# RWKV scan with outputs in a PSUM bank of their own, sums of decays and transposed keys moved in TensorE's order, and half of the inverse's loads on ScalarE's queue

**Profile.** How to read it: one execution, slowest core, us unless ns; L and a number is a source line. 1 busy time by engine, 2 the same in 40 slices (tenths; PEclk the granted TensorE clock), 3 DMA queues, 4 the chain that set the end, 5 groups by cost and what they waited for, 6 DMA issues and landing times.

```text
span 3816.4 us, 56694 instructions
## 1 busy us (share of the span) xinstructions
PE 3333.0 (87%) x24667; PEld 2751.8 (72%) x24667; DVE 2303.4 (60%) x3149; ACT 988.7 (26%) x1464; POOL 416.9 (11%) x218
## 2 busy tenths in 40 slices
PE   7988797578887699999999887995888979999997
PEld 5777685367776377888888676783667768888885
DVE  5768475367775444444444565995555656666666
ACT  4543142121110222111111343112445311121122
POOL 2510053000000400000000122220000101111110
PEclk9998798589998699999999998997999989999998
DMA  4400254112111211111111212104000111111111
GB/s 135 131 28 10 67 165 129 35 31 36 29 36 44 94 66 28 50 50 50 50 50 50 77 39 72 45 28 96 1 1 3 54 57 49 45 56 45 46 54 61
DMA packets 261824, 209.29 MB, mean 55 GB/s; under 512 B 87001, under 2 KB 223976, under 8 KB 260936
## 3 DMA queue, kind: packets, MB, share of 16 engines
q1 hardware_dynamic: 247751, 180.50, 16.1%
q10 hardware_dynamic: 13824, 25.17, 2.1%
HBM read 172.84 MB, written 30.95 MB: 53 GB/s over the span
## 4 chain that ended last, share of the span: by engine, by line
PE 70%; DVE 17%; ACT 6%; DMA 2%; POOL 2%; SPq 2%; issue 2%; DVEq 0%; ACTq 0%; POOLq 0%
PE ps L1922 22%; PE ps L1937 15%; PE ps L1785 5%; PE ps L614 4%; PE ps L615 4%; PE ps L616 4%; PE ps L2599 2%; PE ps L1359 2%; PE ps L2577 2%; DVE s_Z L1528 2%; DVE s_tmp L1527 2%; DVE Yc L2506 2%; PE ps L669 1%; PE ps L2587 1%; SPq L1333 1%
## 5 line engine op out<-in xcount | busy, mean ns | idle before, releaser
L2895 DVE TENSOR_TENSOR H<-H,ps 128x1024 f32<-128x1024 f32 x256 | 312.6, 1221 | 182.5 <-PE ps L1937 175.7
L2087 DVE TENSOR_TENSOR fsum<-fsum,ps 128x1024 f32<-128x1024 f32 x168 | 205.1, 1221 | 311.6 <-PE ps L1937 309.4
L1937 PE MATMUL ps<-dh,hh 128*128 128x512 f32 x864 | 340.3, 394 | 17.9 <-DVE hl L1902 13.2
L1937 PE MATMUL ps<-dl,hh 128*128 128x512 f32 x864 | 338.9, 392 | 0.0
L1937 PE MATMUL ps<-dh,hl 128*128 128x512 f32 x864 | 338.9, 392 | 0.0
L1922 PE MATMUL ps<-hn_h,uh 128*128 128x512 f32 x704 | 275.6, 392 | 7.0 <-DVE ul L1626 4.6
L1922 PE MATMUL ps<-hn_l,uh 128*128 128x512 f32 x704 | 274.9, 391 | 0.0
L1922 PE MATMUL ps<-hn_h,ul 128*128 128x512 f32 x704 | 274.8, 390 | 0.0
L1922 PE MATMUL ps<-hx_h,uh 128*128 128x512 f32 x512 | 201.2, 393 | 7.8 <-DVE hx_l L1902 5.3
L1937 PEld LDWEIGHTS ps<-dh,hh 128*128 128x128 f32 x864 | 163.9, 190 | 55.9 <-DVE hl L1902 14.4
L1922 PE MATMUL ps<-hx_l,uh 128*128 128x512 f32 x512 | 201.1, 393 | 0.0
(11 more groups left out here) (473 smaller groups left out, 7734.2 us busy)
## 6 DMA issues: line engine op xcount, KB each, us to landing
aw<-in_w_ada_dram ACTq DMA_DIRECT2D x96, 256.0 KB, 2.9
uw<-in_w_mlp_dram SPq DMA_DIRECT2D x32, 512.0 KB, 4.2
dw<-in_w_mlp_dram SPq DMA_DIRECT2D x32, 512.0 KB, 5.2
uw<-in_ffn_gate_dram SPq DMA_DIRECT2D x22, 512.0 KB, 4.0
uw<-in_ffn_up_dram SPq DMA_DIRECT2D x22, 512.0 KB, 5.3
dw<-in_ffn_down_dram SPq DMA_DIRECT2D x22, 512.0 KB, 6.0
cw<-in_w_in_dram SPq DMA_DIRECT2D x20, 512.0 KB, 3.9
o_w<-in_w_out_dram SPq DMA_DIRECT2D x16, 512.0 KB, 13.5
```

What stands on the lines that cost most here:

```text
L1937: mm = pe.e.matmul(ps[:, 2 * pair + hf, :], v[s][:, blk(t)], w[:, half(hf)], start=(m == 0), stop=(m == 2))
L2087: return dve.c.tensor_tensor(f, f, new, ALU.add) if g else dve.c.tensor_copy(f, new)
L2895: return dve.c.tensor_tensor(h, h, self.ps[:, 4 + 2 * (t % 2):6 + 2 * (t % 2), :], ALU.add)
```

**Starting point.**

| What | Value |
|---|---|
| Median of 3 runs | 3825.01 us (3813.8 to 3825.13) |
| The profiled execution: its own time | 3817.68 us |
| The profiled execution: its span | 3816.4 us |
| Busy over the span: PE, DVE, ACT | 3333.0, 2303.4, 988.7 us |
| The scan, 780 to 1225 us of the span: PE, DVE, ACT busy | 352.79, 309.84, 64.89 us |
| 900 to 1190 us of the span: PE, DVE, ACT busy | 233.23, 209.51, 41.83 us |
| Granted TensorE clock from 900 to 1190 us | 0.94 |
| A load of `sig` (512 KB), issue to landing | 4.2 us |
| A load of `ZZ` (16 KB), issue to landing, median | 1.8 us |

**Reference program.**

```python
def rwkv7_scan(r, decay, k, v, kk, b, reverse):
    B, T, H, N = r.shape
    xs = tuple(jnp.moveaxis(t, 1, 0) for t in (r, decay, k, v, kk, b))

    def step(S, inp):
        r_t, w_t, k_t, v_t, kk_t, b_t = inp
        sa = jnp.einsum('bhij,bhj->bhi', S, -kk_t)
        S = (S * w_t[:, :, None, :] + sa[..., None] * b_t[:, :, None, :]
             + v_t[..., None] * k_t[:, :, None, :])
        return S, jnp.einsum('bhij,bhj->bhi', S, r_t)

    S0 = jnp.zeros((B, H, N, N), r.dtype)
    _, y = lax.scan(step, S0, xs, reverse=reverse)
    return jnp.moveaxis(y, 0, 1)
```

**Modification.** The outputs `yy` go to bank 2 of each direction, in place of bank 3, which the state's update uses, and TensorE no longer waits for that update ahead of them. The sums of decays move from between `l4` and `p5` to ahead of `p4`. The turned keys `tr` move from ahead of `p4` to between `p4` and `l4`; `p4` and the two levels change places among banks 0 and 1. Four of the eight loads of `ZZ` are issued by ScalarE, under a counter of their own.

```diff
@@ -224,6 +224,7 @@
         self.t_k, self.t_r = ([self.transfer(f"{n}{k}") for k in range(8)] for n in ("t_k", "t_r"))
         self.t_b = [self.transfer(f"t_b{k}") for k in range(4)]
         self.t_lat = [self.transfer(f"t_lat{k}") for k in range(2)]
+        self.t_zb = self.transfer("t_zb")
         self.t_x = [self.transfer(f"t_x{k}") for k in range(3)]
         self.t_a = [self.transfer(f"t_a{k}") for k in range(4)]
         self.t_w = [self.transfer(f"t_w{n}") for n in range(2)]
@@ -1338,9 +1339,7 @@
             sp.wait_ge(self.t_z["out", n])
             if n >= 2:
                 sp.wait_ge(pe["l4", n - 2, 1], dve["zz", n - 2, 1])
-            for k in range(8):
-                sp.e.dma_start(self.ZZ[n % 2][16 * k:16 * k + 16, :, :, :, 16 * (k % 4):16 * (k % 4) + 16].rearrange("i x d w c -> i (x d w) c"),
-                               zd[n % 2, k].rearrange("x d w i c -> i (x d w) c")).then_inc(*self.t_z.one("in", n))
+            self.inverse_back(sp, self.t_z, n, range(0, 8, 2))
         self.meet(sp, "rwkv_scan")
 
     def hb(self, d, b, at=0):
@@ -1390,8 +1389,8 @@
                     pe.wait_ge(dve["scaled", u, d])
                     if u % 2 and (u + 3) // 2 < NBLK:
                         pe.wait_ge(act["Ei", (u + 3) // 2, d])
-                    elif u:
-                        pe.wait_ge(act["U", u - 1, d])
+                    if u:
+                        pe.wait_ge(act["U", u - 1, d], dve["y", u - 1, d])
                     self.heads_pe(d, 2, CH, 0, ((lambda l, H: MM[H, l, 0, :], v), (lambda l, H: AR[H, l, 0, :], lambda l, H: S[H, l, :])), "rh", u, d)
             if n < NSUB:
                 AR_n = self.AR[n % 3]
@@ -1415,9 +1414,23 @@
                     self.heads_pe(d, 3, CH, 0, ((lambda l, H: BKT[H, l, 1, :], v), (lambda l, H: BKT[H, l, 0, :], lambda l, H: self.U[H, l, :])), "ss", u, d)
             if u >= 0:
                 for d in range(2):
-                    pe.wait_ge(dve["S", u, d])
-                    self.heads_pe(d, 3, CH, 0, ((lambda l, H: S[H, l, :], lambda l, H: AR[H, l, 1, :]), (v, lambda l, H: MM[H, l, 1, :]),
-                                                (lambda l, H: self.U[H, l, :], lambda l, H: NM[H, l, 1, :])), "yy", u, d)
+                    self.heads_pe(d, 2, CH, 0, ((lambda l, H: S[H, l, :], lambda l, H: AR[H, l, 1, :]), (v, lambda l, H: MM[H, l, 1, :]),
+                                                  (lambda l, H: self.U[H, l, :], lambda l, H: NM[H, l, 1, :])), "yy", u, d)
+            if u % 2 == 0 and (u + 4) // 2 < NBLK:
+                if u >= 0:
+                    pe.wait_ge(act["U", u, 1], dve["y", u, 1])
+                else:
+                    pe.wait_ge(act["Ei", 0, 1])
+                self.cum_pe((u + 4) // 2)
+            NM_m, ZZ, ZZ2 = self.NM[m % 3], self.ZZ[m % 2], self.ZZ2
+            if 0 <= m < NSUB:
+                pe.wait_ge(self.t_z["in", m], self.t_zb["in", m])
+                for d in range(2):
+                    if n < NSUB:
+                        pe.wait_ge(dve["mm", n, d])
+                    else:
+                        pe.wait_ge(dve["xt", u, d])
+                    self.heads_pe(d, 1, CH, 0, ((lambda l, H: NM_m[H, l, 0, :], lambda l, H: ZZ[H, l % 4, l // 4, 0, :]),), "p4", m, d)
             if n < NSUB:
                 for d in range(2):
                     pe.wait_ge(dve["nm", n, d])
@@ -1428,39 +1441,30 @@
                                                  start=True, stop=True)
                     tr.then_inc(*pe.one("tr", n, d))
             if 0 <= m < NSUB:
-                NM_m, ZZ, ZZ2 = self.NM[m % 3], self.ZZ[m % 2], self.ZZ2
-                pe.wait_ge(self.t_z["in", m])
-                for d in range(2):
-                    if n < NSUB:
-                        pe.wait_ge(act["BKT", n, d])
-                    else:
-                        pe.wait_ge(dve["xt", u, d])
-                    self.heads_pe(d, 0, CH, 0, ((lambda l, H: NM_m[H, l, 0, :], lambda l, H: ZZ[H, l % 4, l // 4, 0, :]),), "p4", m, d)
-            if 0 <= m < NSUB:
                 for d in range(2):
                     pe.wait_ge(dve["t4", m, d])
                     if n < NSUB:
-                        pe.wait_ge(dve["mm", n, d])
+                        pe.wait_ge(act["BKT", n, d])
                     for x in range(4):
                         for H in H01:
-                            pe.e.matmul(ps[H, 4 * d + 1, x * PART:x * PART + CH], ZZ[H, x, d, 1, :], self.T[H, 4 * d + x, :], start=True, stop=True)
-                            mm = pe.e.matmul(ps[H, 4 * d + 1, x * PART + CH:(x + 1) * PART], self.T[H, 4 * d + x, :], ZZ[H, x, d, 1, :],
+                            pe.e.matmul(ps[H, 4 * d, x * PART:x * PART + CH], ZZ[H, x, d, 1, :], self.T[H, 4 * d + x, :], start=True, stop=True)
+                            mm = pe.e.matmul(ps[H, 4 * d, x * PART + CH:(x + 1) * PART], self.T[H, 4 * d + x, :], ZZ[H, x, d, 1, :],
                                              start=True, stop=True)
                     mm.then_inc(*pe.one("l4", m, d))
-            if u % 2 == 0 and (u + 4) // 2 < NBLK:
-                if u >= 0:
-                    pe.wait_ge(act["U", u, 1], dve["y", u, 1])
-                else:
-                    pe.wait_ge(act["Ei", 0, 1])
-                self.cum_pe((u + 4) // 2)
-            if 0 <= m < NSUB:
                 for d in range(2):
                     pe.wait_ge(dve["zz", m, d])
-                    self.heads_pe(d, 0, CH, 0, ((lambda l, H: NM_m[H, l, 0, :], lambda l, H: ZZ2[H, l, 0, :]),), "p5", m, d)
+                    self.heads_pe(d, 1, CH, 0, ((lambda l, H: NM_m[H, l, 0, :], lambda l, H: ZZ2[H, l, 0, :]),), "p5", m, d)
                 for d in range(2):
                     pe.wait_ge(dve["t5", m, d])
-                    self.heads_pe(d, 1, CH, 0, ((lambda l, H: self.T[H, l, :], lambda l, H: ZZ2[H, l, 1, :]),), "l5", m, d)
+                    self.heads_pe(d, 1, CH, 256, ((lambda l, H: self.T[H, l, :], lambda l, H: ZZ2[H, l, 1, :]),), "l5", m, d)
         self.meet(pe, "rwkv_scan")
+
+    def inverse_back(self, eng, counter, n, ks):
+
+        zd = self.dram["zd"]
+        for k in ks:
+            eng.e.dma_start(self.ZZ[n % 2][16 * k:16 * k + 16, :, :, :, 16 * (k % 4):16 * (k % 4) + 16].rearrange("i x d w c -> i (x d w) c"),
+                            zd[n % 2, k].rearrange("x d w i c -> i (x d w) c")).then_inc(*counter.one("in", n))
 
     def rwkv_scan_act(self):
         pe, act, dve, ps = self.pe, self.act, self.dve, self.ps
@@ -1489,6 +1493,11 @@
                 for d in range(2):
                     act.wait_ge(pe["uu", u, d])
                     act.e.activation(self.U[:, L[d]], self.hb(d, 2, 256), ACTF.Copy).then_inc(*act.one("U", u, d))
+            if 0 <= u + 1 < NSUB:
+                act.wait_ge(self.t_z["out", u + 1])
+                if u >= 1:
+                    act.wait_ge(pe["l4", u - 1, 1], dve["zz", u - 1, 1])
+                self.inverse_back(act, self.t_zb, u + 1, range(1, 8, 2))
             if u + 2 < NSUB:
                 for d in range(2):
                     act.wait_ge(pe["tr", u + 2, d])
@@ -1575,27 +1584,28 @@
                     tok = self.gla_where(u // 2, u % 2)[d][0]
                     yv = self.B[:, 0:4, tok:tok + CH]
                     dve.wait_ge(pe["yy", u, d])
-                    dve.e.tensor_tensor(yv, yv, self.hb(d, 3), ALU.add).then_inc(*dve.one("y", u, d))
+                    dve.e.tensor_tensor(yv, yv, self.hb(d, 2), ALU.add).then_inc(*dve.one("y", u, d))
             if u + 3 < NSUB:
                 products(u + 3)
             if u >= 0 and m < NSUB:
+                dve.wait_ge(dve["S", u, 1])
                 for d in range(2):
                     dve.e.tensor_tensor(Sn[:, L[d]], Sn[:, L[d]], rep_last(self.F[m % 3][:, L[d]], CH), ALU.mult).then_inc(*dve.one("scaled", m, d))
             if 0 <= m < NSUB:
                 for d in range(2):
                     dve.wait_ge(pe["p4", m, d])
-                    dve.e.tensor_tensor(self.T[:, L[d]], self.hb(d, 0), rep(self.lev_mask[:, 0, d], 4), ALU.mult).then_inc(*dve.one("t4", m, d))
+                    dve.e.tensor_tensor(self.T[:, L[d]], self.hb(d, 1), rep(self.lev_mask[:, 0, d], 4), ALU.mult).then_inc(*dve.one("t4", m, d))
             if 0 <= m < NSUB:
                 for d in range(2):
                     dve.wait_ge(pe["l4", m, d])
                     dve.e.tensor_tensor(self.ZZ2[:, L[d]], self.ZZ[m % 2][:, :, d],
-                                        self.fb(d, 1).rearrange("p l (w c) -> p l w c", w=2), ALU.subtract).then_inc(*dve.one("zz", m, d))
+                                        self.fb(d, 0).rearrange("p l (w c) -> p l w c", w=2), ALU.subtract).then_inc(*dve.one("zz", m, d))
                 for d in range(2):
                     dve.wait_ge(pe["p5", m, d])
-                    dve.e.tensor_tensor(self.T[:, L[d]], self.hb(d, 0), rep(self.lev_mask[:, 1, d], 4), ALU.mult).then_inc(*dve.one("t5", m, d))
```

(3 more changed lines are left out.)

**Forecast.** VectorE was taken to set the scan's pace, by when its products start and its waits inside the levels. Even steps' 23 us and odd steps' 21 us add 44 us to 3825: 3869 us, range 3838 to 3890.

**After the run.** Change in run time: +2.1%.

The changed kernel took 3897.71 us (median of 4 runs, 3893.44 to 3900.43) against 3819.41 us of the kernel before (4 runs, 3811.6 to 3825.13): a ratio of 1.0211, with an interval of 1.0184 to 1.0238. It is slower by about 78 us. The profiled executions have spans of 3893.8 and 3816.4 us.

What follows compares the result with a forecast made beforehand.

Steps and rivals of the forecast that it cites:

- The path that the forecast named: VectorE's products wait for turned keys, now behind the ZZ and sig loads: 3.3 us later in odd steps, 8.3 in even.
- TensorE's work ahead of the products: After the loads land, p4 and half the keys take 1.9 us in odd steps; with the sums, 6.2 us in even.
- This step of the prediction: In TensorE's order the turned keys stand behind p4 and the ZZ loads, in even steps also behind sums and sig.
- When the loads land: With four ZZ issues fewer, p4 starts some 2.3 us earlier in odd steps; sig is issued at 992.1, not 994.10.
- what comes back inside the levels: Waiting VectorE saves inside the inverse's levels: 4.4 us in each even step, 0.8 us in each odd one.
- The wait of 4.44 us for the sums: VectorE's idle time in the even step for the sums of decays between level four and p5, said to go away.
- the wait for `N`: VectorE's wait of 0.58 us in the odd step, said to make up most of the 0.8 us coming back.
- Even steps: Scan steps with sums: products 8.3 us later, 4.4 us back, net +3.9 us in 6 steps, 23 us.
- Odd steps: Scan steps without sums: products 3.3 us later, 0.8 us back, net +2.6 us in about 8 steps, 21 us.
- Ways to the other side: ZZ and sig land early, keys are turned about when before, the 4.44 us is gained: about 3800 us; faster, chance 0.06.
- some waiting for outputs: VectorE's waiting for the outputs in the scan, listed among what goes away, with no size given.

**Why the prediction had the direction right and the size wrong.**

The change made the kernel 78 us slower, 3897.71 us against 3819.41 us. The forecast was slower by 44 us, 3869 us, with a range of 3838 to 3890 us; the time measured lies above it. The path that the forecast named was the right one. What failed was the size of two terms in its sum: it put TensorE's work ahead of the products at 1.9 us in an odd step and 6.2 us in an even one, where 3.55 and 7.66 us were measured, and it let 0.8 and 4.4 us come back inside the levels of the inverse, where nothing and 2.4 us came back.

**The main cause.** VectorE's products of a chunk overwrite the buffer that TensorE turns for the chunk before, so they wait for the turned keys (the transposes that TensorE makes from that buffer). The change put these behind `p4`, the first matmuls of the inverse's levels, which need the loads of `ZZ`, and in even steps behind the sums of decays, which need the load of `sig`. VectorE's wait ahead of the products rose from 0.51 to 11.47 us in one even step and from 0.57 to 6.07 us in one odd step. With the turned keys alone moved to the front again the kernel took 3809.21 us, a ratio of 0.9964 to the kernel before. With the order left as changed but two buffers for the keys, so that the products need not wait for them, it took 3824.24 us, a ratio of 1.0003. This step of the prediction, that the products wait for the keys and the keys for the loads, held. The Trainium skill, page "PSUM — Partial Sum Buffer", section "Engine vs sequencer instructions", says that ScalarE's, VectorE's and GpSimd's queues are strict FIFO and that matmuls start and complete in program order. The traces agree: in that even step VectorE had freed the bank for the keys 2.5 us into the step, and TensorE turned them 14.6 us into it, behind the sums and `p4`.

**When the loads land.** Four issues fewer on SyncE's queue were to save 2.0 us for `sig` and 2.3 us for `ZZ`. They did: the sums started 8.97 us into an even step on average (forecast 8.8), `p4` 6.38 us into an odd one (forecast 6.35). The 2.3 us were more than half of the 3.99 us that eight issues take, and no row gave the rest, so that this size came out so near has some luck in it. With all eight loads back on one queue the kernel took 3928.12 us.

**The term that was too small: TensorE's work between the landing and the products.** For `p4` and half of the keys in an odd step the prediction added 1.9 us; it took 3.55 us. For sums, `p4` and half of the keys in an even step it added 6.2 us; it took 7.66 us. The durations came from the trace of before, where the granted clock was 0.81 over both of the rows used, the sums of 4.58 us and `p4` of 1.32 us; the sums followed other matmuls there, and `p4` an idle time of 2.62 us. Now TensorE stands idle for 4.64 us (in one odd step) or 6.62 us (in one even one) ahead of this work. Over `p4` and half of the keys the granted clock was 0.54 to 0.61 in six odd steps, close to the lower of the two levels, 1.2 of 2.4 GHz; over the stretch with the idle time ahead of it, it had been 1.00 in the one odd step that was looked at. Over the whole stretch of the six even steps it was 0.68 to 0.80. With extra matmuls in the idle time the clock over the same work was 1.00 in all twelve steps, and the stretches took 2.18 and 5.67 us; the kernel took 3900.39 us all the same, because the extra matmuls ran past the landing of the loads. From these numbers the lower clock is worth about 1.37 us in each of 8 odd-like steps and 2.0 us in each of 6 even ones, an estimate of 23 us of the 78. At full clock the odd step's 2.18 us would still have been 0.3 us above the forecast of 1.9 us. The Trainium skill, page "TensorE: Matmul & The Clock Gate", section "HAM oscillation — how this bites in real kernels", describes this very pattern: a matmul loop that waits for a transfer in each pass starts each pass at the lower clock. The trace agrees, by the 0.54 to 0.61 above.

**The term that was too large: what comes back inside the levels.** The prediction gave 4.4 us back in each even step and 0.8 us in each odd one, read off one pair of steps. On average the stretch from the products to the substitution at the end of the step fell from 14.00 to 11.64 us in even steps, so 2.4 us came back, and in odd steps it was 11.68 and 11.75 us, so nothing did. Two things were missed. The wait of 4.44 us for the sums, which was to go, was the longest of its kind; the other five even steps had one of 3.58 or 3.59 us, as this row of the kernel before shows:

```profile
950.60 0.89 DVE L1595 TENSOR_TENSOR s_T<-ps,lev_mask 128x256 f32<-128x256 f32 x2 [3.59 <-PE ps L1359]
...
```

And other waits inside the levels stayed or grew. At the place of that wait 0.77 us of waiting is left in the mean of the six even steps, and the waits for level four, just ahead of it, went from 1.82 to 2.45 us in even steps and from 1.76 to 2.71 us in odd ones. In odd steps this took up what the wait for `N` (0.99 us in the mean) gave back. Late keys are not the reason there: with the keys moved to the front again level four was still waited for 2.70 us in odd steps. What lengthened it stays open.

**The sum again.** Even steps: the products start 10.0 us later (forecast 8.3), 2.4 us come back, 7.6 us net (forecast 3.9). Odd steps: 4.2 us later (forecast 3.3), nothing back, 4.3 us net (forecast 2.6, though 3.3 less 0.8 is 2.5). The odd steps' delay was missed by less than the 1.65 us of TensorE's work, since the odd step that was looked at started its products 5.17 us into it and the mean of before is 5.69 us. Over 6 and 8 steps that is 80 us in place of 44 us; the last two steps of the scan, which make no products, gave some 4 us back.

**Ways to the other side.** A faster kernel was given a chance of 0.06, for the case that the loads land before the keys are due. They don't: the sums of decays, which wait for `sig`, start 8.97 us into an even step, and the products of before started 6.64 us into it. Still the change holds a gain that the prediction named as "some waiting for outputs" and gave no term in its sum: with both moves in TensorE's order undone, and with the outputs' own bank and the split loads kept, the kernel took 3792.98 us, a ratio of 0.9928. How those 30 us divide between the bank and the loads wasn't tried. The place of the sums by itself costs 17 us: with them alone back inside the levels it took 3880.49 us.

**What to carry to other kernels.**

Before moving an instruction behind one that waits for a transfer, ask who waits for it only to reuse its buffer; an engine runs in order, so the transfer's latency then passes to all of them, and a second buffer (73 us here) or the old place (88 us here) takes it out again. Before taking the duration of a matmul from a row, look at the granted clock over it and at what TensorE does ahead of it: the same matmuls took 3.55 us behind idle time, at 0.54 to 0.61, and 2.18 us behind other matmuls, at 1.00. Read a step's costs over all of its repetitions: the one wait that I read was 4.44 us, and five of six were 3.58 or 3.59 us. And do not book a wait that will go as time won in full, since of 3.73 us in the mean of the six 2.4 us came back.

**What the runs showed of the hardware that I had not expected.**

Four loads of 16 KB issued from each of two queues at once took 1.77 and 1.86 us to issue, where one queue took 3.99 us for eight, and over the whole execution they landed in a median of 2.0 and 2.1 us against 1.9 us: the issues of both queues ran side by side at almost no cost in landing. Extra matmuls, whose results nobody reads, kept the granted clock at 1.00 through stretches of TensorE's work that otherwise ran at 0.54 to 0.61.
